# Full attentions: ScalarE's exps moved in its order of work, and VectorE's inverse of the sum put ahead of the maximum

**Profiler page.** How to read it: one execution, slowest core, us unless ns; L and a number is a source line. 1 busy time by engine, 2 the same in 40 slices (tenths; PEclk the granted TensorE clock), 3 DMA queues, 4 the chain that set the end, 5 groups by cost and what they waited for, 6 DMA issues and landing times.

```text
span 2700.4 us, 36391 instructions
## 1 busy us (share of the span) xinstructions
PE 2635.6 (98%) x13796; PEld 2212.1 (82%) x13796; DVE 1294.7 (48%) x2701; ACT 1040.3 (39%) x2138; POOL 895.6 (33%) x636
## 2 busy tenths in 40 slices
PE   7999999999999999999999999999999999999998
PEld 6688888878888888888887878888888888888887
DVE  4674466622443355543246834585234343555323
ACT  4484116511444525521226821174024445355111
POOL 3373421033333342223424734200333342322332
PEclk9999999999999999999999999999999999999999
DMA  5101110021111231111420011100211113211122
GB/s 174 37 9 28 49 46 20 1 63 46 43 47 43 69 92 40 31 49 43 159 68 8 9 39 48 46 11 3 68 40 51 47 44 86 74 40 30 49 102 93
DMA packets 201415, 138.02 MB, mean 51 GB/s; under 512 B 20968, under 2 KB 187496, under 8 KB 201208
## 3 DMA queue, kind: packets, MB, share of 16 engines
q1 hardware_dynamic: 186132, 128.84, 16.8%
q10 hardware_dynamic: 15112, 6.86, 0.9%
HBM read 120.77 MB, written 19.10 MB: 52 GB/s over the span
## 4 chain that ended last, share of the span: by engine, by line
PE 89%; DVE 5%; ACT 4%; issue 2%; DMA 1%; POOL 0%; ACTq 0%; POOLq 0%; DVEq 0%; SPq 0%
PE ps L961 24%; PE ps L924 10%; PE ps L926 10%; PE ps L925 10%; PE ps L1211 5%; PE ps L1150 4%; PE ps L1176 3%; PE ps L1027 3%; PE ps L1028 3%; PE ps L1029 3%; PE ps L1124 3%; PE ps L1125 2%; PE ps L1135 2%; ACT prob L1560 1%; PE ps L1456 1%
## 5 line engine op out<-in xcount | busy, mean ns | idle before, releaser
L2399 POOL CAST wh<-wraw 128x1024 fp32r<-128x1024 f32 (+3 forms) x148 | 167.5, 1132 | 1530.0 <-PE ps L926 758.6
L924 PE MATMUL ps<-xh,wh 128*128 128x512 f32 x1072 | 420.2, 392 | 2.2 <-ACT pt_split L1786 2.2
L926 PE MATMUL ps<-xh,wl 128*128 128x512 f32 x1072 | 417.4, 389 | 0.0
L925 PE MATMUL ps<-xl,wh 128*128 128x512 f32 x1072 | 417.2, 389 | 0.0
L2401 POOL TENSOR_TENSOR wl<-wraw,wh 128x1024 fp32r<-128x1024 f32 (+3 forms) x148 | 389.6, 2632 | 11.9
L961 PE MATMUL ps<-xh,wh 128*128 128x512 f32 x912 | 373.1, 409 | 2.6 <-DVE yl L2024 1.1
L961 PE MATMUL ps<-xh,wl 128*128 128x512 f32 x912 | 363.5, 399 | 0.0
L961 PE MATMUL ps<-xl,wh 128*128 128x512 f32 x912 | 362.7, 398 | 0.0
L1615 ACT ACTIVATE gs<-ps 128x512 f32<-128x512 f32 x96 | 57.0, 599 | 518.4 <-PE ps L926 515.2
L924 PEld LDWEIGHTS ps<-xh,wh 128*128 128x128 f32 x1072 | 201.3, 188 | 43.9 <-ACT pt_split L1786 3.0
L926 PEld LDWEIGHTS ps<-xh,wl 128*128 128x128 f32 x1072 | 201.2, 188 | 42.3
(11 more groups left out here) (308 smaller groups left out, 5213.0 us busy)
## 6 DMA issues: line engine op xcount, KB each, us to landing
wraw<-in_w_in_dram SPq DMA_DIRECT2D x128, 512.0 KB, 3.9
acc<-in_x_dram SPq DMA_DIRECT2D x16, 512.0 KB, 7.1
wraw<-in_w_branch_dram SPq DMA_DIRECT2D x64, 128.0 KB, 4.0
wraw<-in_w_out_dram SPq DMA_DIRECT2D x16, 512.0 KB, 3.5
dil_out<-cst ACTq DMA_DIRECT2D x96, 66.0 KB, 1.6
toep<-toep_row SPq DMA_DIRECT2D x16, 256.0 KB
xres<-acc SPq DMA_DIRECT2D x8, 512.0 KB, 2.6
acc<-xres SPq DMA_DIRECT2D x8, 512.0 KB, 6.8
```

The source lines that it names most:

```text
L924: pe.matmul(dst, ah, bh, start=i == 0, stop=False)
L925: pe.matmul(dst, ah, bl, start=False, stop=False)
L926: last = pe.matmul(dst, al, bh, start=False, stop=i == len(ks) - 1)
L2399: inc(pool.tensor_copy(high, raw), w_hi[l])
```

**Old kernel.**

- time, median of 3: 2698.17 us (2698.03 to 2700.34)
- profiled execution: 2702.24 us, span 2700.4 us
- granted TensorE clock, mean: 0.999
- busy over the span: TensorE 98%, VectorE 48%, ScalarE 39%, GpSimd 33%
- busy in 160 to 180 us (attention A, layer 0): TensorE 19.61, VectorE 15.56, ScalarE 16.66, GpSimd 14.21 us of 20
- busy in 440 to 460 us (attention B, layer 0): TensorE 19.60, VectorE 16.85, ScalarE 15.00, GpSimd 0 us of 20
- TensorE weight loads for logits (line 1124) idle until ScalarE's exps ended: 14.8 us, 34 times

**Task.**

```python
def dense_attention(q, k, v):
    b, s, hk, g, d = q.shape
    scale = d ** -0.5
    ...
    def attend(q_blk):                     # 128 queries at a time
        logits = jnp.einsum("bqkgd,bskd->bkgqs", q_blk, k).astype(jnp.float32) * scale
        p = jax.nn.softmax(logits, axis=-1).astype(v.dtype)
        return jnp.einsum("bkgqs,bskd->bqkgd", p, v)
    ...
# in each layer:
y_a = dense_attention(q_a[:, :, :, None, :], k_a, kv[..., MLA_NOPE:])
y_b = dense_attention(q_b, k_b, b_v)
y = jnp.concatenate([y_a, y_b, y_c, y_d], axis=-1) * jax.nn.silu(gate_path)
```

**Modification.** Two places, on two engines. ScalarE, in both attentions: the exps of a step's own unit s instead of s-1, and behind the copy of high part 1 rather than ahead of it; in branch A it scales unit s-1 instead of s-2. VectorE, in branch A: the inverse of the sum of unit s-1 ahead of the maximum of unit s instead of behind it.

```diff
@@ ScalarE @@
                         later = LATER[n]
                         for s, begun, paired, _ in dense_steps(b):
-                            if later and begun(s - 2):
-                                x, c = s - 2, (s - 2) % U_MAX
+                            if later and begun(s - 1):
+                                x, c = s - 1, (s - 1) % U_MAX
                                 act.wait_ge(sums_set[l], x + 1)
                                 some = units[x]["prob"][:, 0:HALF]
                                 inc(act.activation(some, some, ACT.Copy, scale=rs[:, c:c + 1]), first_scaled[l])
-                            if begun(s - 1):
-                                exps(s - 1, u0)
                             if begun(s - 2 - later):
                                 high_part(s - 2 - later, 1)
+                            if begun(s):
+                                exps(s, u0)
                             if paired(s - 3 - later):
                                 u = units[s - 3 - later]
                                 pair = (s - 3 - later) // 2
@@ VectorE @@
+                        if later and begun(s - 1):
+                            sum_inverse(s - 1)
                         if begun(s):
                             maxima(s, u0)
-                        if later and begun(s - 1):
-                            sum_inverse(s - 1)
                         if paired(s - 5):
```

**After the run.** The kernel now needs 2.5% more time.

The changed kernel takes 2767.02 us (2766.76 to 2767.66, 4 runs) against 2699.26 us of the kernel before on the same chip: ratio 1.0249, 95% interval 1.0236 to 1.0261, so 67.8 us slower. The profiled execution took 2767.0 us, with a span of 2765.2 us and a mean granted clock of 0.997.

A forecast was written before the change was run, and what follows sets the result against it. TensorE, busy 98% of the span, bounded the kernel before; a longer loop through ScalarE and VectorE would add 30 x 1.92 = 58 us, less a little from the ramps: 56 us, so 2754 us, range 2725 to 2778.

The forecast's parts named there:

- the loop: Both attentions: high part 0, rest, maximum, exps in a row, 3.60 us a step; adds 0.75 and 1.17 us a pair.
- the overlap of neighbours: First attention: successive operations on one engine overlap, taken to pay for the sum's inverse and the semaphores; no size given.
- the forecast way by the maximum: VectorE's next maximum (1.217 us) stands behind the rest (0.686 us), and the next exps (1.10 us) wait for it.
- the steady loop: About 15 of each attention's 16 pairs, over two layers: 30 x 1.92 = 58 us lost.
- the ramps: Outside the steady pairs of the attentions: they win a little, taking the 58 us loss to 56 us.
- The other side: Both attentions: early maxima hide the loop, TensorE loses about 0.3 us of waits a pair: 2680 us; faster 0.07.

**Why the prediction was right.**

The exps are ScalarE's exponentials of one unit, the high part its copy of transposed probabilities out of PSUM (two to a unit, 0 and 1), and the rest what VectorE subtracts after it; two units make a pair, whose product ScalarE empties.

**The main cause, as forecast.** The prediction was that the exps, once ahead of high part 0 in ScalarE's order, make each step run high part, rest, maximum, exps in a row, because VectorE takes that rest ahead of its next maximum. The kernel got 67.8 us slower (2699.26 to 2767.02 us), and putting the exps alone back behind high part 0 gave 2708.65 us, 58.4 us of it. The timeline of the changed kernel shows ScalarE idle up to 1.40 us ahead of its exps in the second attention, and VectorE 1.16 us ahead of the rest: both wait, in turn, for each other. A useless VectorE addition of 0.21 us ahead of that rest cost the changed kernel 26.4 us over 128 steps, and the kernel before 5.7 us, though VectorE had idle time in both.

**The loop's length.** The forecast was 3.60 us a step and 7.58 us a pair with the emptying of the product, from sums of durations. In the second attention pairs took, from exps to exps, 7.44 and 7.77 us in turn (449.96 to 457.40 to 465.17), 7.60 on average, the longer with a multiplication by the gate on VectorE between rest and maximum. Before they took 6.24 and 6.61 us in turn, 6.43 on average, against 6.41 in the forecast. So here the loop and its price of 1.17 us a pair came out as forecast.

**Where luck came in.** In the first attention pairs took 7.82 us (160.72 to 168.54 to 176.36), against 6.83 and 7.03 us in turn before: 0.89 us more a pair and not 0.75. The way that the forecast had named is not the one that ScalarE waited for there. Its exps waited three times for a maximum, 3.4 us in all and only in the filling, and its scaling waited 31 times, 24.5 us, for the sum's inverse, which the forecast had taken as paid for by the overlap of neighbours. The loop goes by high part 0, rest, inverse, scaling, high part 1 and exps. That it is as long as the forecast way by the maximum (both end at 168.5 us in the timeline) was not seen ahead, and that the first attention's time came out nearly right is luck. With VectorE's order left as before, which puts the maximum ahead of that inverse, the same steps took 4.75 us and not 3.64.

**The sum.** Predicted were 30 x 1.92 = 58 us for the steady loop, less 2 us that the filling and draining would win. From the first to the last exps of the four attentions the changed kernel spent 60.1 us more (12.9 and 12.8 in the first attention, 17.6 and 16.8 in the second), of the 64.8 us by which the profiled span grew (the profiled execution of the kernel before, 2702.24 us, lay above its median). The term with the wrong sign is the ramps. In layer 0 the first two pairs of the first attention took 12.8 us and not 10.2, and from the first exps to the first emptied product it took 17.7 instead of 12.9 us. The steps are 3.64 us long there already, before TensorE has any product to do (exps at 126.33, 129.97 and 133.61): the loop binds in the filling too. TensorE's clock was also at its lower level from 120 to 125 us in this run; what that added to the filling was not separated. The other 4.7 us of the span, outside the exps of the four attentions, were not traced.

**The other side.** That VectorE would reach its maxima early enough, for 2680 us, did not happen: the exps waited 26 times for a maximum in one layer of the second attention, 27.6 us. The gain that it was to bring was there, as TensorE's weight loads for the logits stood idle for 3.0 us until exps ended instead of 14.8 us, but the loop cost more than that. Nor is the loss the later emptying of the product: with the emptying back ahead of the exps the kernel took 2762.23 us, 4.8 us less.

**What was not in the prediction.** The VectorE half, the inverse ahead of the maximum, was counted as costing nothing. Alone, it took 25.7 us (2726.45 us), since VectorE, as its timeline reads, then waits for exps of the same step before it takes the rests that TensorE's transposes wait for. Yet the ScalarE half without it took 2829.95 us, 63 us more than both halves together. In the first attention the inverse ahead of the maximum is thus the better order once the scaling is early, and the worse one otherwise.

**What to carry to other kernels.**

When an operation is moved ahead on one engine, ask which operations it now stands in front of, follow them over the other engines in their program order, and see whether the way leads back to it; if so, add up whole durations round the loop and compare with the bounding engine's step. The busy shares of 75 to 84% that VectorE and ScalarE had in the attentions before the change gave no sign of this: in such a loop the engines wait for each other in turn. A small useless operation put into the suspected loop, in both kernels, shows whether it binds.

**What the runs showed of the hardware.**

VectorE kept to its program order. With VectorE's order changed alone, rests whose high parts were done by 162.76 us started at 163.60 us, behind a maximum and a pair's addition that they do not need, and these stood behind an inverse that had waited 1.01 us. The Trainium skill, page "PSUM — Partial Sum Buffer", section "Engine vs sequencer instructions", states that the queues of ScalarE, VectorE and GpSimd are strict first in, first out; the trace agrees for VectorE, with that 0.84 us.

TensorE's granted clock fell to its lower level of 1.2 GHz in the changed kernel's first filling: it was at 0.92 of full speed from 115 to 120 us, in which TensorE was busy for 3.39 of 5 us, and at 0.50 from 120 to 125 us. The columns are the stretch, its length, busy time and count of PE, PEld, DVE, ACT and POOL, the granted clock, and DMA:

```profile
115.00:120.00 5.00, 3.39 (x18) 2.65 (x17) 2.11 (x4) 2.85 (x4) 0.00 (x0) 0.92 0.00 0
120.00:125.00 5.00, 5.00 (x12) 3.32 (x12) 2.27 (x4) 3.29 (x6) 2.67 (x4) 0.50 0.00 0
```

In the kernel before, TensorE was busy the same 3.39 us from 115 to 120 us, and the clock stayed at 1.00 there and in the next 5 us:

```profile
115.00:120.00 5.00, 3.39 (x20) 2.66 (x19) 2.38 (x5) 3.44 (x5) 0.00 (x0) 1.00 0.00 0
```

So these rows don't show what makes the difference. The mean clock of the whole run, 0.997 against 0.999, leaves it, as an estimate, some 5.5 us at most of the 67.8 us (0.002 of 2765 us).
